# First feed-forward: one plain pair of slots in place of two, ten pairs as seven products in place of nine, and the norm's sums moved behind the second product

**Profile.** The page is one execution under the profiler, slowest core; times in us unless marked ns, Lnnn a source line. Parts: engine busy times, 40 slices in busy tenths (PEclk is TensorE's granted clock), DMA queues, the critical chain, the costliest instruction groups (busy, mean ns, idle before and its releaser), DMA issues.

```text
span 1515.6 us, 23598 instructions
## 1 busy us (share of the span) xinstructions
PE 1499.8 (99%) x9156; PEld 1342.4 (89%) x9156; DVE 1071.5 (71%) x1279; ACT 746.5 (49%) x1102; POOL 54.2 (4%) x101
## 2 busy tenths in 40 slices
PE   8999999999999999999999999999999999999998
PEld 7899998889888889899999888788888888889997
DVE  5888884326856847888886665788888865736883
ACT  6545443226566327544444224567676633344554
POOL 1000000001100002000000001000000000000001
PEclk9999999999999999999999999999999999999999
DMA  6233323232232231333335663222223132322331
GB/s 198 84 112 102 96 80 139 93 101 84 71 101 84 84 107 60 97 99 100 95 111 196 234 208 83 56 72 67 56 82 83 56 111 84 111 84 88 108 112 56
DMA packets 135044, 153.33 MB, mean 101 GB/s; under 512 B 3728, under 2 KB 123660, under 8 KB 134972
## 3 DMA queue, kind: packets, MB, share of 16 engines
q1 hardware_dynamic: 131712, 137.38, 28.8%
q0 software_dynamic: 3024, 14.88, 2.9%
q10 hardware_dynamic: 236, 0.06, 0.0%
HBM read 150.08 MB, written 2.23 MB: 100 GB/s over the span
## 4 chain that ended last, share of the span: by engine, by line
PE 96%; DVE 2%; ACT 1%; issue 0%; DMA 0%; DVEq 0%; ACTq 0%
PE ps L2531 20%; PE ps L2696 20%; PE ps L2533 19%; PE ps L2532 19%; PE ps L2701 10%; PE ps L2896 1%; PE ps L2997 1%; PE ps L3007 1%; PE ps L2981 1%; PE ps L2980 1%; PE ps L3006 1%; PE ps L2614 0%; PE ps L2963 0%; PE ps L2674 0%; DVE wl L1543 0%
## 5 line engine op out<-in xcount | busy, mean ns | idle before, releaser
L2531 PE MATMUL ps<-ah,wh 128*128 128x512 f32 (+1 forms) x1136 | 434.8, 383 | 4.2 <-DVE wl L1944 1.5
L2533 PE MATMUL ps<-ah,wl 128*128 128x512 f32 (+1 forms) x1136 | 426.1, 375 | 0.0
L2532 PE MATMUL ps<-al,wh 128*128 128x512 f32 (+1 forms) x1136 | 425.4, 375 | 0.0
L1543 DVE TENSOR_TENSOR wl<-raw,wh 128x2048 fp32r<-128x2048 f32 x59 | 135.2, 2291 | 191.2 <-ACT wh L830 190.9
L2531 PEld LDWEIGHTS ps<-ah,wh 128*128 128x128 f32 x1136 | 214.1, 188 | 43.4 <-issue 2.3
L2533 PEld LDWEIGHTS ps<-ah,wl 128*128 128x128 f32 x1136 | 213.7, 188 | 38.9
L2532 PEld LDWEIGHTS ps<-al,wh 128*128 128x128 f32 x1136 | 214.2, 189 | 34.7
L830 ACT ACTIVATE wh<-raw 128x2048 fp32r<-128x2048 f32 x60 | 114.7, 1911 | 234.0 <-PE ps L2533 230.4
L2696 PE MATMUL ps<-al,wh 128*128 128x256 f32 x704 | 172.7, 283 | 0.0
L2696 PE MATMUL ps<-ah,wh 128*128 128x256 f32 x704 | 172.7, 283 | 0.0
L2696 PEld LDWEIGHTS ps<-al,wh 128*128 128x128 f32 x704 | 135.2, 192 | 0.1
(11 more groups left out here) (436 smaller groups left out, 2545.7 us busy)
## 6 DMA issues: line engine op xcount, KB each, us to landing
raw<-in_w_ffn_in SPq DMA_DIRECT2D x74, 512.0 KB, 3.6
raw<-in_w_in SPq DMA_DIRECT2D x52, 512.0 KB, 4.3
raw<-in_w_ffn_out SPq DMA_DIRECT2D x22, 1024.0 KB, 5.0
ada_raw<-in_w_ada POOLq DMA_DIRECT2D x8, 1536.0 KB, 7.1
raw<-in_w_mix_in SPq DMA_DIRECT2D x10, 1024.0 KB, 5.3
raw<-in_w_ffn_in SPq DMA_DIRECT2D x7, 1024.0 KB, 5.2
raw<-in_w_in SPq DMA_DIRECT2D x6, 1024.0 KB, 5.6
raw<-in_w_mix_out SPq DMA_DIRECT2D x4, 1024.0 KB, 4.9
```

Source lines behind the costliest of these rows:

```text
L1543: nc.vector.tensor_tensor(wl[n % 2][:], raw[n % 2][:], wh[n % 2][:].bitcast(fp32), ALU.subtract).then_inc(lo_done, 2 if n + 1 in AHEAD else 1)
L2531: nc.tensor.matmul(bank, w[0], m[0], start=start, stop=False, skip_group_check=shared)
L2532: nc.tensor.matmul(bank, w[0], m[1], start=False, stop=False, skip_group_check=shared)
L2533: return nc.tensor.matmul(bank, w[1], m[0], start=False, stop=stop, skip_group_check=shared)
```

**Starting point.**

- median of 3 runs: 1517.25 us (1517.13 to 1517.38)
- the profiled execution: 1517.3 us, span of its instructions 1515.6 us
- granted TensorE clock, mean: 0.999
- busy: PE 99%, DVE 71%, ACT 49%, POOL 4%
- TensorE's waits: 4.7 us for the first x, 1.5 us for the first low weights, under 1.3 us each elsewhere

**Task.**

```python
def rmsnorm(x, g):
    x32 = x.astype(jnp.float32)
    y = x32 * lax.rsqrt(jnp.mean(x32 * x32, axis=-1, keepdims=True) + EPS)
    return (y * g.astype(jnp.float32)).astype(x.dtype)

def swiglu(x, w_in, w_out):
    gate, up = jnp.split(x @ w_in, 2, axis=-1)
    return (jax.nn.silu(gate) * up) @ w_out
...
        h = swiglu(rmsnorm(x, norm_ffn1_pre[l]), w_ffn1_in[l], w_ffn1_out[l])
        x = x + FFN_RESIDUAL_SCALE * rmsnorm(h, norm_ffn1_post[l])
```

**Change tried.**

`PLAIN` becomes `(1, 2)`. The first feed-forward does one plain pair, slots 0 and 1, and ten seven-product pairs. With slots 2 and 3 gone, what ran beside them has another place:

- ScalarE makes all eight gained copies of x at once after its copies of x, then S1 and the high part of B11, four squares, the high part of T1, four squares, a load of the root's table, S4, S3, S2. The squares go into eight tiles of `hid` and not into the two of `sq`.
- VectorE makes the x sums, sum T1, and the low parts, then reads the vectors out, then adds the eight squares in three additions of 1024 elements (`first_squares`), which leaves two tiles. Then come S4's and S3's low parts, sum T3, S2's.
- TensorE sums these two tiles (`first_sums`) in bank 1 behind product T1 and spreads the root there behind product T2. Ahead of T1 it waits for `par_ready`, because T1's bank 5 holds the vectors.
- The variance comes after the low part of T3 on VectorE (`inverse`), the root after ScalarE's high part of B21, the row copy and scaled gate after the low part of T4, the silu after the high part of T4, `plain_hidden` late in the first pair. The second pair's B11 in bank 1 waits for the scaled gate.
- SP loads the first pair's blocks in place of slots 2 and 3. Slot counts of all later stages shift by two.

```diff
 NFO = KF // 2
-PLAIN = (2, 2)
...
+
+                def plain_silu(i):
+
                     act.wait_ge(gt_done, i + (PLAIN_AT[f] + 1))
                     nc.scalar.activation(sg, gt, ACT.Silu).then_inc(silu_done, 1)
 
@@ -1044,9 +1049,14 @@
                     used(2)
                     product(gate2, BANK5)
                     high(5, i, n)
...
                         high(1, i, n + 1)
 
-                plain(0)
-                moving_sum(sh[:, 0, :, :], "S1")
-                moving_sum(sh[:, 2, :, :], "S4")
-                moving_sum(sh[:, 1, :, :], "S3")
-                plain(PLAIN[f] - 1)
-                act.wait_ge(slot_used, base_out - 1)
-                high(0, 0, first_pair)
-                high(1, 0, first_pair)
...
+
+                if f:
+                    plain(0)
+                    moving_sum(sh[:, 0, :, :], "S1")
+                    moving_sum(sh[:, 2, :, :], "S4")
+                    moving_sum(sh[:, 1, :, :], "S3")
+                    plain(PLAIN[f] - 1)
+                    act.wait_ge(slot_used, base_out - 1)
+                    high(0, 0, first_pair)
+                    high(1, 0, first_pair)
+                else:
+                    act.wait_ge(x_act, 4)
+                    act.wait_ge(x_ready, 2)
+                    for k in range(KD // 2, KD):
...
+                    for j in range(KD // 2):
+                        first_square(j)
+                    high(1, 0, first_pair)
+                    for j in range(KD // 2, KD):
+                        first_square(j)
+                    load_root(3)
+                    moving_sum(sh[:, 2, :, :], "S4")
+                    moving_sum(sh[:, 1, :, :], "S3")
                 pair(0, 0, begin=True)
                 pair(0, 1)
                 with act.Fori(1, (SEVEN[f] - 1) // 2) as i:
@@ -1113,22 +1147,6 @@
             hi(1)
             for q in (0, 1):
                 x_copy(1, q)
-
-            def turned(j, k):
-                if j == 0:
-                    act.wait_ge(x_act, 4)
-                    act.wait_ge(x_ready, 2)
-                elif j == 2:
-                    hi(2)
-                elif j == 4:
-                    act.wait_ge(x_ready, X_DVE)
-
-            squares(0, turned)
...
 
+                def root_rows(bank):
+
+                    dve.wait_ge(rb_done, NORM[stage] + 1)
+                    chain.link(nc.vector.tensor_copy(rstd[:], ps[:, bank, :]))
+                    scaled_gate(0)
+
                 def plain():
 
-                    if f:
-                        lo_ahead(base_in + 3)
-                        lo(base_in + 2)
-                        inverse(stage, 4)
-                    else:
-                        inverse(stage, 4)
-                        lo(base_in + 3)
-                    dve.wait_ge(rb_done, NORM[stage] + 1)
-                    chain.link(nc.vector.tensor_copy(rstd[:], ps[:, 4, :]))
-                    scaled_gate(0)
+                    lo_ahead(base_in + 3)
+                    lo(base_in + 2)
+                    inverse(stage, 4)
+                    root_rows(4)
...
                     if begin:
-                        plain_hidden(PLAIN[f] - 1)
+                        if f:
+                            plain_hidden(PLAIN[f] - 1)
                         moving_low(al[:, 0:KD // 2, COLS[1]], ah[:, 0:KD // 2, COLS[1]], xg_quarter(f, 0, 0), 4)
                         low(2, i, n)
...
                     low(4, i, n)
+                    if begin and not f:
+                        inverse(stage, BANK1[1])
                     low(5, i, n)
                     if not end:
                         weight_sum("T1", i, n + 1)
                     low(6, i, n)
+                    if begin and not f:
+                        root_rows(BANK1[1])
                     if end:
                         unit(0)
                     used(4)
...
                         low(1, i, n + 1)
+                        if begin and not f:
+                            plain_hidden(0)
...
-                plain()
                 x11, x12, x21, x22 = (xg_quarter(f, *at) for at in ((0, 0), (0, 1), (1, 0), (1, 1)))
+
+                def first_squares():
+
+                    for n in range(1, 4):
+                        dve.wait_ge(sq_done, 2 * n + 2)
+                        if n > 1:
+                            dve.wait_ge(acc_step, 2 * n - 2)
+                        nc.vector.tensor_tensor(hid[:, 2:4, :], hid[:, 2:4, :], hid[:, 2 * n + 2:2 * n + 4, :], ALU.add).then_inc(acc_step, 2)
+
+                if f:
+                    plain()
...
                 weight_sum("T1", 0, first_pair, before=f > 0)
+                if not f:
+                    moving_low(sl[:, 0, :, :], sh[:, 0, :, :], x22, 1)
+                    low(0, 0, first_pair)
                 dve.wait_ge(s_sum, 4 * f + 3)
                 nc.vector.tensor_tensor(x12, x12, x11, ALU.subtract).then_inc(s_sum, 1)
-                weight_sum("T2", 0, first_pair, before=f > 0)
-                moving_low(sl[:, 0, :, :], sh[:, 0, :, :], x22, 1)
-                scaled_gate(PLAIN[f] - 1)
+                if f:
+                    weight_sum("T2", 0, first_pair)
+                    moving_low(sl[:, 0, :, :], sh[:, 0, :, :], x22, 1)
+                    scaled_gate(PLAIN[f] - 1)
+                else:
+                    low(1, 0, first_pair)
+                    weight_sum("T2", 0, first_pair, before=False)
+                    vectors_read()
+                    first_squares()
                 moving_low(sl[:, 2, :, :], sh[:, 2, :, :], x12, 2)
                 moving_low(sl[:, 1, :, :], sh[:, 1, :, :], x21, 3)
-                low(0, 0, first_pair)
-                low(1, 0, first_pair)
+                if f:
+                    low(0, 0, first_pair)
+                    low(1, 0, first_pair)
                 weight_sum("T3", 0, first_pair)
                 pair(0, 0, begin=True)
...
-            for j in range(1, 7):
-                if j == 2:
-                    lo(2)
-                dve.wait_ge(sq_done, j + 1)
-                if j > 1:
-                    dve.wait_ge(acc_step, j - 1)
-                nc.vector.tensor_tensor(acc[:], sq[:, 0, :] if j == 1 else acc[:], sq[:, j % 2, :], ALU.add).then_inc(acc_step, 1)
-            dve.wait_ge(par_mm, 2)
-            chain.link(nc.vector.tensor_copy(par[:, KD:n_par], ps[:, 5, KD:n_par]))
-            for name in ("norm_ffn1_post", "norm_ffn2_post"):
-                cols = par[:, col[name]:col[name] + KD]
-                last = nc.vector.tensor_scalar(cols, cols, 0.5, None, ALU.mult)
-            last.then_inc(par_ready, 1)
+            def vectors_read():
+
...
+            def first_sums(bank):
+
+                pe.wait_ge(acc_step, 6)
+                for b in range(TB):
+                    for c in range(2):
+                        last = nc.tensor.matmul(ps[:, bank, b * P:(b + 1) * P], hid[:, 2 + c, b * P:(b + 1) * P], ones[:],
+                                                start=b == 0 and c == 0, stop=b == TB - 1 and c == 1)
+                last.then_inc(sum_done, 1)
...
                     elif name == "B11" and begin:
-                        pe.wait_ge(*((branch_read, 7) if f == 2 else (gt_done, PLAIN_AT[f] + PLAIN[f])))
+                        pe.wait_ge(*((branch_read, 7) if f == 2 else (gt_done, PLAIN_AT[f] + PLAIN[f]) if f else (x_ready, X_DVE)))
+                    if k in ahead:
+                        ahead[k]()
...
                     last.then_inc(p_used, 1)
+                    if k in behind:
+                        behind[k]()
...
-                    def vectors_and_sums(j):
+                    def vectors_turned(j):
                         if j == 0:
                             pe.wait_ge(x_act, 2)
                         elif j == 4:
                             pe.wait_ge(x_act, 4)
                             pe.wait_ge(par_in, 16 * (len(vectors) - 1))
                             nc.tensor.transpose(ps[:, 5, 0:n_par], par_rows[0:n_par, :], ident[0:n_par, 0:n_par]).then_inc(par_mm, 1)
-                        elif j == 7:
-                            sums(stage, 4)
-
-                    in_slot(base_in + 1, 0, 2, (ah, al), steps=vectors_and_sums)
-
-                    def spread_here(j):
-                        if j == 2:
-                            spread(stage, 4)
-
-                    pe.wait_ge(x_ready, X_DVE)
-                    in_slot(base_in + 2, 0, 0, (ah, al), steps=spread_here)
-                    pe.wait_ge(hid_ready, 1)
-                    in_slot(base_in + 3, 0, 2, (ah, al))
+
+                    in_slot(base_in + 1, 0, 2, (ah, al), steps=vectors_turned)
...
+                    products(f, 0, 0, begin=True)
+                    products(f, 0, 1)
                 else:
                     first_pairs()
-                products(f, 0, 0, begin=True)
-                products(f, 0, 1)
+                    products(f, 0, 0, begin=True, ahead={1: lambda: pe.wait_ge(par_ready, 1)},
```

(2 more changed lines are left out.)

46 lines of the change are left out of this document (31 added, 15 removed).

**Outcome.** Change in run time: +0.34%.

| | before | after |
|---|---|---|
| median of seven runs, us | 1517.25 (1517.08 to 1517.38) | 1522.18 (1522.10 to 1523.72) |
| profiled execution, us | 1517.3 | 1522.1 |
| its span, us | 1515.6 | 1520.4 |
| start of the output projection, us | 241.44 | 246.11 |

The ratio is 1.0034, with an interval of 1.0024 to 1.0043: the kernel became 4.9 us slower. The forecast was 4.6 us, 1521.9, and the range 1519.5 to 1525.0.

A forecast was written before the change was run, and what follows sets the result against it. TensorE, 96% of the chain, was taken as the bound, with VectorE's queue delaying the first pair: 6.3 us of waits against 1.8 gained made +4.6 with rounding, 1517.3 + 4.6 = 1521.9 us, range 1519.5 to 1525.0.

The forecast's parts named there:

- The swap alone: First feed-forward with ten seven-product pairs and no wait: projection at 239.65 instead of 241.44, -1.8 us.
- VectorE's queue: VectorE's in-order operations from 28.5 us, opened by ScalarE's gained copies, set T2 at 47.65 and the spread at 52.7.
- The four waits: TensorE waits ahead of T1 0.5, the sums of squares 0.8, T2 2.8 and the spread 2.2 us: 6.3 in sum.
- The fourth term: TensorE's wait for the root ahead of the spread, 2.2 us: T2 ends at 50.5, the spread starts at 52.7.
- Rival 1: The clock falls in the gap ahead of T2, slowing T2 or also B22: 1522.6 to 1525.5, chance 0.12.
- a granted clock under 1.00 near 48 to 54: Listed sign that the forecast is wrong: the clock below full level around T2 and the spread; no size given.
- The other half of the rival: Product B22 of the first pair also runs at half rate after T2: 2.9 us more.
- Rivals 2 and 3: Rival 2: VectorE not the limit, not slower, 1515.5, chance 0.03. Rival 3: half of the waits bind, 1518.7, chance 0.10.
- Rival 4: VectorE's backlog reaches the second pair; T2's or B22's low part missed by an operation: +1.1 us, 1523.0, chance 0.09.
- No more waits from B22 on: From product B22 of the first pair on, VectorE's low parts come before TensorE asks: no further wait.

The follow-up runs named there:

- no_adds: The changed kernel with VectorE's three additions of squares cut to one column each; median 1519.80 us, +2.5 to the kernel before.
- gain_split: The changed kernel with two of the eight gained copies of x on VectorE instead of ScalarE; median 1520.92 us, +3.7 to the kernel before.
- Filled: The changed kernel with nine unread matmuls behind the sums of squares, in the gap ahead of T2; median 1522.12 us, +4.9 to the kernel before.
- vectors_early: The changed kernel with the vectors read out ahead of the fourth x sum on VectorE; median 1523.66 us, +6.2 to the kernel before.
- spread_late: The changed kernel with the spread of the root behind product B22 instead of behind T2; median 1521.96 us, +4.7 to the kernel before.
- rearranged: The changed kernel with two gained copies on VectorE, the spread behind B22, the plain hidden product at the second pair's end; median 1520.48 us, +3.0.

**Why the prediction was right.**

| step | forecast | measured |
|---|---|---|
| VectorE's queue opens | 28.5 | 28.39 |
| B11 starts | 36.0 | 35.87 |
| T1 | 39.4 | 39.27 |
| sums of squares | 43.1 | 43.07 |
| T2 | 47.65 | 47.61 |
| spread | 52.7 | 52.67 |
| projection | 246.05 | 246.11 |

- **What bounds it.** Steady pairs at TensorE's own rate: from the spread to the projection it is seven products less the three that are done (B11, T1, T2), then nine pairs of 20.16 us, with no wait between, as forecast. The stretch before 52.67 us belongs to VectorE, which the chain shows directly.
- **The swap alone, -1.8 us.** No run had all of the waits removed, so this term was not measured by itself. That the sum of it and the waits comes out within 0.1 us at the projection supports it: 0.120 us per matmul of 256 columns is what B11's rows show (35.87 to 37.79 for 16).
- **VectorE's queue.** Added up operation by operation from the gained copies, it was right at each of its readings to 0.15 us. The chained addition was taken at 1.27 us and measured 3.94 / 3 = 1.31. That it is a queue that counts, and not the things that TensorE names as releasers, no_adds and gain_split showed from both sides: 3.2 us less work gives 3.1 us, a start 1.06 us earlier gives 1.05.
- **The four waits, 6.3 us in sum.** Taken from start to start they are 0.5, 0.9, 2.8 and 2.2 us, against 0.5, 0.8, 2.8 and 2.2 forecast; the idle times in the record are smaller, since a matmul's duration reaches over the start of the next. The fourth term did not look as put: T2 took 4.6 us and not 2.9, and only 0.43 us of wait was left ahead of the spread. Only their sum reaches the end.
- **Rival 1, the clock.** Its mechanism came in the profiled run: the clock fell to 0.50 at T2. That is one of the prediction's own signs of being wrong, a granted clock under 1.00 near 48 to 54, so on this point its picture failed. The number held because the wait for the root stood behind T2 and hid the loss. The rival's price was wrong. It was put at 0.7 us by holding all of T2 at half rate, to 53.4; the clock was back before the end, T2's last eight matmuls took the usual time but 0.2 us, and T2 ended at 52.2 (50.92 + 1.31), ahead of the root. Filled shows that it cost nothing. The other half of the rival, B22 at 1.2 GHz, was put at 2.9 us; where it is seen, in vectors_early, it is 1.5 together with the spread. At most one of the changed kernel's seven runs is long in this way, against three of five in vectors_early. Nothing in the prediction says why it would be rare, so that part of the hit is luck.
- **Rivals 2 and 3** fell: every start in the table is within 0.15 us of the forecast.
- **Rival 4, a wait in the second pair,** did not come, but it was nearer than the prediction let see. Its account of the second pair has the low weights of T2 and not the bank that T2 writes. In the changed kernel ScalarE's copy that frees the bank starts at 69.47 and ends at 70.07, and T2 starts at 70.43; in spread_late, where T2 has to wait for the same copy, it starts 0.1 us behind it. "No more waits from B22 on" held with a margin of under 0.3 us.
- **The rest.** The projection is 4.67 us later, the span 4.8 and the medians 4.9. Of these last 0.3 us, 0.1 lie after the projection and 0.1 in how the profiled runs stand to the medians; they are of the size of the spread of a kernel's runs, and no cause was looked for.

No version beat the kernel before. The best with all of the computation, rearranged, is 3.0 us behind it. Not tried were one plain pair with the sums still inside slot 1, and all eight squares summed by TensorE without additions.

**What to carry to other kernels.**

Before taking out work of the engine that sets the time, add up what the other engines do under its cover: the two slots cost TensorE 22 us, and gave VectorE 22 us in which TensorE needed nothing of the next pair. When several waits of one engine go back to one in-order queue of another, they are readings of one delay: taking one out moves it to the next, and only less work ahead of the last reading, or an earlier start of the queue, shortens the time. Moving that work to GpSimd beside two-input operations of VectorE can cost VectorE more than it is relieved of, here 6.5 us against 3.9.
